# Key projection in halves between the attention heads, with two key pairs in memory

**Trace summary.** The page is one execution under the profiler, slowest core; times in us unless marked ns, Lnnn a source line. Parts: engine busy times, 40 slices in busy tenths (PEclk is TensorE's granted clock), DMA queues, the critical chain, the costliest instruction groups (busy, mean ns, idle before and its releaser), DMA issues.

```text
span 463.9 us, 5518 instructions; the slowest of 8 cores (459.6 to 463.9 us)
## 1 busy us (share of the span) xinstructions
PE 421.7 (91%) x2203; PEld 352.4 (76%) x2203; DVE 340.0 (73%) x435; ACT 241.5 (52%) x295; POOL 18.6 (4%) x16
## 2 busy tenths in 40 slices
PE   1799999998999999999999879988868999999993
PEld 1588887887889999988888768866656777788882
DVE  3887770677895481298206999977989899999865
ACT  3475660634673332257106667643755576687750
POOL 0200000420000000000000230000000000000000
PEclk9999999999999999999999999989989999999998
DMA  7986005000470600092004999874799999999501
GB/s 198 309 257 193 0 1 181 1 0 0 121 247 2 183 1 2 0 260 103 1 0 125 299 303 336 293 233 135 211 324 295 317 338 307 332 311 338 217 0 45
DMA packets 40137, 79.11 MB, mean 171 GB/s; under 512 B 3352, under 2 KB 3752, under 8 KB 40112
## 3 DMA queue, kind: packets, MB, share of 16 engines
q1 hardware_dynamic: 40112, 78.77, 55.0%
HBM read 78.24 MB, written 0.52 MB: 170 GB/s over the span
## 4 chain that ended last, share of the span: by engine, by line
PE 56%; DVE 31%; issue 6%; ACT 4%; DMA 2%; SPq 1%; DVEq 0%; ACTq 0%
PE pair L479 49%; DVE fast L1161 12%; DMA plain<-in_w_in 2%; DVE fast L1413 2%; DVE plain L1278 2%; DVE mx L1461 2%; DVE fast L1412 2%; PE pair L522 2%; DVE plain L1432 2%; PE pair L617 1%; DVE plain L1548 1%; DVE plain L1547 1%; DVE fast L1535 1%; PE pair L734 1%; PE pair L571 1%
## 5 line engine op out<-in xcount | busy, mean ns | idle before, releaser
L479 PE MATMUL pair<-fast 128*128 128x512 f32 (+2 forms) x1656 | 360.4, 375 | 11.9 <-DVE fast L1161 4.3
L479 PEld LDWEIGHTS pair<-fast 128*128 128x128 f32 x1656 | 287.1, 191 | 69.4 <-issue 7.5
L1161 DVE TENSOR_TENSOR fast<-plain,fast 128x2048 fp32r<-128x2048 f32 (+1 forms) x66 | 149.9, 2294 | 12.3 <-ACT fast L886 12.1
L886 ACT CAST fast<-plain 128x2048 fp32r<-128x2048 f32 (+1 forms) x66 | 125.4, 1910 | 48.9 <-PE pair L479 37.6
L920 ACT ACTIVATE plain<-pair,cols 128x128 f32<-128x128 f32 x64 | 23.2, 465 | 10.7 <-PE pair L522 10.5
L1412 DVE CAST fast<-fast 64x512 fp32r<-64x512 f32 x16 | 8.8, 551 | 23.9 <-PE pair L479 23.4
L1063 ACT COPY plain<-pair 128x1024 f32<-128x1024 f32 x4 | 4.1, 1014 | 23.3 <-PE pair L479 23.3
L734 PEld LDWEIGHTS pair<-plain 128*128 128x128 f32 x128 | 15.5, 192 | 0.7
L1266 DVE TENSOR_SCALAR plain<-plain,omlb,lb 128x1024 f32<-128x1024 f32 x4 | 3.2, 812 | 16.9 <-ACT plain L897 16.9
L734 PE MATMUL pair<-plain 128*128 128x64 f32 x128 | 15.1, 271 | 0.0
L891 ACT ACTIVATE rstd<-mv,eps 128x1 f32<-128x1 f32 x10 | 3.1, 310 | 21.2 <-DVE mv L1171 10.1
(11 more groups left out here) (173 smaller groups left out, 351.3 us busy)
## 6 DMA issues: line engine op xcount, KB each, us to landing
plain<-in_w_ff SPq DMA_DIRECT2D x32, 1024.0 KB, 15.9
plain<-in_w_in SPq DMA_DIRECT2D x19, 1024.0 KB, 11.7
plain<-in_w_o SPq DMA_DIRECT2D x4, 1024.0 KB, 16.8
plain<-in_w_pg SPq DMA_DIRECT2D x4, 1024.0 KB, 15.2
plain<-in_x SPq DMA_DIRECT2D x7, 512.0 KB, 14.0
plain<-in_w_in SPq DMA_DIRECT2D x2, 1040.0 KB, 9.7
plain<-in_w_a SPq DMA_DIRECT2D x2, 1024.0 KB, 19.1
plain<-in_w_b SPq DMA_DIRECT2D x2, 1024.0 KB, 15.7
```

Of the source, the lines that this page charges most:

```text
L479: ins = mm(o, stationary, moving, start=first and i == 0, stop=last and i == 2)
L886: nc.scalar.copy(R(w_hi_at(w), n), F(w_lo_at(w), n)).then_inc(w_hi, 1)
L1161: V.tensor_tensor(R(w_lo_at(w), cut), F(w_lo_at(w), cut), R(w_hi_at(w), cut).bitcast(F32), ALU.subtract).then_inc(w_lo_dve, 1)
```

**Timings so far.**

| what | us |
|---|---|
| device time, median of 3 (range) | 467.62 (466.67 to 468.05) |
| the profiled execution's own time | 465.68 |
| span of the profiled core, the slowest of 8 | 463.9 (cores 459.6 to 463.9) |
| PE busy | 421.7 (91%) |
| DVE busy | 340.0 (73%) |
| ACT busy | 241.5 (52%) |
| DMA read from HBM | 78.24 MB |

**Reference program.**

```python
h = layer_norm(x, ln0_g, ln0_b)
proj = jnp.einsum('bsd,dn->bsn', h, w_in[i])
(hg_q, hg_f, hg_i, hg_g, fx_q, fx_k, fx_v, fx_f, gate_a, gate_b) = jnp.split(proj, split_at, axis=-1)
y_a = hgrn2_branch(hg_q, hg_f, hg_i, hg_g, lb, hg_norm_g[i])      # gated linear recurrence, 4 heads of 128
y_b = fox_branch(fx_q, fx_k, fx_v, fx_f, fox_fb[i])               # causal softmax attention, 8 heads of 64,
                                                                  # logits + decay c[t] - c[s]
merged = (jax.nn.sigmoid(gate_a) * jnp.einsum('bsc,cd->bsd', y_a, w_a[i])
          + jax.nn.sigmoid(gate_b) * jnp.einsum('bsc,cd->bsd', y_b, w_b[i]))
mix = jnp.einsum('bsd,de->bse', merged, w_o[i])
h = layer_norm(DEEPNORM_ALPHA * h + mix, ln1_g[i], ln1_b[i])
ff = squared_relu(h @ w_ff1[i]) @ w_ff2[i]                        # 1024 -> 4096 -> 1024
ple = jax.nn.sigmoid(jnp.einsum('bsd,de->bse', h, w_pg[i])) * jnp.einsum('bsp,pd->bsd', p[i], w_p[i])
h = layer_norm(DEEPNORM_ALPHA * h + ff + ple, ln2_g[i], ln2_b[i])
```

**Change tried.** Three halves of the key projection stay ahead of the attention; the other five stand in `beside` of heads 0 to 4, each before that head's half of a gate's projection. The halves leave PSUM one by one (`keys_out`), and the keys of two pairs of heads lie in memory in place of four. From head 2 on, the copy of the high keys into the other 64 partitions is a DMA issued by ScalarE (`keys_move`) in place of two VectorE copies. The memory plan follows: four raw slots for pieces in place of six, two extra slots until the keys' weights, five extra slots from piece 22 (`a`) on that wait for the last key half (`keys_used`), and two more from ff1 on (before: nine extra slots in all, three of them from `a` on and six from ff1 on). The high halves of the keys' weights keep two of the four high slots until then. The rows of the first layer norm are loaded before the keys' weights, those of the second one before ff1. In ff1, the relu moves from VectorE to ScalarE, VectorE multiplies the result by the value in PSUM, and the turning of the hidden values stands behind the whole job instead of in its middle.

```diff
-RAW_SLOTS, HIGH_SLOTS = 6, 4
-
-FF1 = W["ff1", 0]
-SLOT_T2, SLOT_HG, SLOT_XL6, SLOT_X6, SLOT_SG, SLOT_T0 = (RAW_SLOTS + i for i in range(3, 9))
-FREED = {RAW_SLOTS: range(W["a", 0], NW - 8), RAW_SLOTS + 1: range(W["a", 0], W["p"]),
-         RAW_SLOTS + 2: range(W["a", 0], W["p"]), SLOT_T2: range(FF1, NW), SLOT_HG: range(FF1 + 2, NW),
-         SLOT_XL6: range(FF1 + 3, NW), SLOT_X6: range(FF1 + 5, NW), SLOT_SG: range(FF1 + 6, NW),
-         SLOT_T0: range(FF1 + 7, NW)}
+RAW_SLOTS, HIGH_SLOTS = 4, 4
+
+
+LAST_BESIDE_KEYS = W["gb", 0] + 1
+
+SLOT_L0, SLOT_L1, SLOT_XH0, SLOT_XH2, SLOT_XH4, SLOT_XL0, SLOT_XL2, SLOT_HG, SLOT_XH6 = (
+    RAW_SLOTS + i for i in range(9))
+AFTER_KEYS = (SLOT_XH0, SLOT_XH2, SLOT_XH4, SLOT_XL0, SLOT_XL2)
+FREED = {SLOT_L0: range(0, W["fk"]), SLOT_L1: range(0, W["fk"]), SLOT_XH0: range(W["a", 0], NW),
+         SLOT_XH2: range(W["a", 0], NW), SLOT_XH4: range(W["a", 0], NW - 8), SLOT_XL0: range(W["a", 0], NW),
+         SLOT_XL2: range(W["a", 0], NW), SLOT_HG: range(W["ff1", 0] + 1, NW),
+         SLOT_XH6: range(W["ff1", 0] + 5, NW)}
...
+def _high_slots():
+
+    last, found = {}, []
+    for w in range(NW):
+        if w < W["ga", 0]:
+            slot = w % HIGH_SLOTS
+        elif w < W["a", 0]:
+            slot = 2 + w % 2
+        else:
+            slot = (w - W["a", 0]) % HIGH_SLOTS
+        found.append((slot, last.get(slot)))
+        last[slot] = w
+    return found
...
             def load_piece(w):
                 slot, _, before = SLOTS[w]
                 if before is not None:
-                    sp.wait_ge(w_used, before + 1)
-                elif slot == SLOT_T2:
-                    sp.wait_ge(k_high, NFX)
-                    sp.wait_ge(k_low, NFX)
+                    wait_used(sp, before)
+                elif slot in AFTER_KEYS:
+                    sp.wait_ge(keys_used, 1)
                 elif slot == SLOT_HG:
                     sp.wait_ge(sc_done, NFX)
...
-            for n in range(NPAIR):
-                for hf in range(2):
-                    if n == 1:
-                        pe.wait_ge(fq_out, 1)
-                    elif n >= 2:
-                        pe.wait_ge(k_out, n - 1)
-                    ins = feature_job(bank[2 * (n % 2) + hf], W["fk"], n, hf)
-                    if (n, hf) == (NPAIR - 1, 1):
-                        ins.then_inc(w_used, 2)
-                    else:
-                        ins.then_inc(k_done, 1)
-                    if (n, hf) == (0, 0):
-                        pe.wait_ge(fq_out, 1)
-                        for i in range(NPAIR):
-                            ins = turn(bank[7][:, i * P:(i + 1) * P], F(H_FQ + i * P, P), ident[:, :])
-                        ins.then_inc(fq_turned, 1)
-                    elif (n, hf) == (1, 0):
-                        pe.wait_ge(emb_in, 16)
-                        pe.wait_ge(fqt_ready, 1)
-                        pe.wait_ge(q_low, 1)
-                        for i in range(PLE // P):
-                            ins = turn(bank[7][:, i * P:(i + 1) * P], emb[:, i * P:(i + 1) * P], ident[:, :])
-                        ins.then_inc(emb_turned, 1)
+            def keys_half(q):
+
+                n, hf = q // 2, q % 2
+                if q >= 2:
+                    pe.wait_ge(k_out, max(q, 1) if q > 2 else 1)
+                ins = feature_job(bank[1 if q == 1 else 0], W["fk"], n, hf)
+                if q == 2 * NPAIR - 1:
+                    ins.then_inc(keys_used, 1)
+                else:
+                    ins.then_inc(k_done, 1)
+
+            keys_half(0)
+            pe.wait_ge(fq_out, 1)
+            for i in range(NPAIR):
+                ins = turn(bank[7][:, i * P:(i + 1) * P], F(H_FQ + i * P, P), ident[:, :])
+            ins.then_inc(fq_turned, 1)
+            keys_half(1)
+            keys_half(2)
+            pe.wait_ge(emb_in, 16)
+            pe.wait_ge(fqt_ready, 1)
+            pe.wait_ge(q_low, 1)
+            for i in range(PLE // P):
+                ins = turn(bank[7][:, i * P:(i + 1) * P], emb[:, i * P:(i + 1) * P], ident[:, :])
+            ins.then_inc(emb_turned, 1)
...
+                if h >= 2:
+                    pe.wait_ge(k_moved[h % 2], 32 * (h // 2))
...
-            ya_tiles, yb_tiles = flat(H_YAH, H_YAL), flat(X_YBH, X_YBL)
-            pe.wait_ge(k_out, 3)
-            own_job(bank[0], W["ga", 0], 2, own_x)
-            pe.wait_ge(k_out, NPAIR)
+            ya_tiles, yb_tiles = flat(H_YAH, H_YAL), flat(L_YBH, L_YBL)
+            pe.wait_ge(k_out, 2)
+            own_job(bank[1], W["ga", 0], 2, own_x)
 
             def beside(h):
 
+                if h + 3 < 2 * NPAIR:
+                    keys_half(h + 3)
                 if h < 6:
                     name, i = (("ga", 1), ("gb", 0), ("gb", 1))[h // 2]
-                    if h % 2 == 0 and h >= 2:
-                        pe.wait_ge(gx_out, h // 2)
-                    own_job(bank[(h // 2 + 1) % 2], W[name, i] + h % 2, 1, own_x, first=h % 2 == 0, last=h % 2 == 1,
+                    if h % 2 == 0:
+                        pe.wait_ge(gx_out, h // 2 + 1)
+                    own_job(bank[1], W[name, i] + h % 2, 1, own_x, first=h % 2 == 0, last=h % 2 == 1,
                             k0=4 * (h % 2))
                 elif h == 6:
                     pe.wait_ge(ya_hi, 1)
                     pe.wait_ge(ya_lo, 1)
-                    pe.wait_ge(gx_out, 3)
+                    pe.wait_ge(k_out, 2 * NPAIR)
                     own_job(bank[0], W["a", 0], 1, ya_tiles)
...
                 own_job(bank[j % 2], W["ff1", j], 1, h1_tiles, last=False)
+                pe.wait_ge(h1_lo, 2)
+                own_job(bank[j % 2], W["ff1", j] + 1, 1, h1_tiles, first=False, k0=4)
                 if j:
                     turn_hidden(j - 1)
-                pe.wait_ge(h1_lo, 2)
-                own_job(bank[j % 2], W["ff1", j] + 1, 1, h1_tiles, first=False, k0=4)
 
...
+            def keys_out(q):
+
+                n, hf = q // 2, q % 2
+                if q == 2 * NPAIR - 1:
+                    act.wait_ge(keys_used, 1)
+                else:
+                    act.wait_ge(k_done, q + 1)
+                if n >= 2:
+                    act.wait_ge(k_low, 2 * n - 2)
+                nc.scalar.copy(F(T_K + (n % 2) * D + hf * HALF, HALF), bank[1 if q == 1 else 0]).then_inc(k_out, 1)
+
             def keys_high(h):
 
-                act.wait_ge(k_out, h // 2 + 1)
+                act.wait_ge(k_out, 2 * (h // 2) + 2)
                 if h >= 2:
                     act.wait_ge(sc_done, h - 1)
                 rows = head_rows(h)
-                nc.scalar.copy(R(KEYS[h % 2])[rows, :], F(T_K + (h // 2) * D)[rows, :]).then_inc(k_high, 1)
-
-            for n in range(NPAIR):
-                if n == NPAIR - 1:
-                    act.wait_ge(w_used, W["fk"] + 2)
-                else:
-                    act.wait_ge(k_done, 2 * n + 2)
-                nc.scalar.copy(F(T_K + n * D), pair[n % 2][:, :]).then_inc(k_out, 1)
-                if n == 0:
-                    act.wait_ge(emb_turned, 1)
-                    nc.scalar.copy(embh[:, :], bank[7][:, 0:PLE]).then_inc(emb_hi, 1)
-                    keys_high(0)
-                    keys_high(1)
-            weights_high(16, 17)
+                nc.scalar.copy(R(KEYS[h % 2])[rows, :], F(T_K + (h // 2) % 2 * D)[rows, :]).then_inc(k_high, 1)
+
+            def keys_move(h):
+
+                act.wait_ge(k_high, h + 1)
+                for hf, at in enumerate(KEYS_LOW[h % 2]):
+                    cols = slice(hf * HALF, (hf + 1) * HALF)
+                    act.dma_start(R(at, HALF)[head_rows(h + 1), :].bitcast(F32),
+                                  R(KEYS[h % 2])[head_rows(h), cols].bitcast(F32)).then_inc(k_moved[h % 2], 16)
+
+            keys_out(0)
+            keys_out(1)
+            keys_high(0)
+            keys_high(1)
+            keys_out(2)
+            act.wait_ge(emb_turned, 1)
+            nc.scalar.copy(embh[:, :], bank[7][:, 0:PLE]).then_inc(emb_hi, 1)
+            weights_high(16)
...
                 A(F(T_PROB[h % 2]), pair[1][:, :], ACT.Exp, bias=nmx[:, h % 2:h % 2 + 1],
                   accum_out=psm[:, h:h + 1]).then_inc(p_ready, 1)
+                if h in (2, 4, 6):
+                    gate_out(h // 2)
+                if h <= 4:
+                    weights_high(17 + h)
+                if h + 3 < 2 * NPAIR:
+                    keys_out(h + 3)
                 if h + 2 < NFX:
                     keys_high(h + 2)
-                if h in (2, 4, 6):
-                    gate_out(h // 2)
-                if h == 0:
-                    weights_high(18)
+                    keys_move(h + 2)
+                if h == EARLY_HEADS - 1:
+                    weights_high(22, 23, 24)
                 if h == EARLY_HEADS:
                     yb_high(0, EARLY_TILES)
-                weights_high(19 + h)
+                if h >= EARLY_HEADS:
+                    weights_high(19 + h)
 
 
             yb_high(1, LATE_TILES)
```

(97 more changed lines are left out.)

58 lines of the change are left out of this document (30 added, 28 removed).

**Estimate beforehand.** TensorE was taken as the bound before the attention, VectorE in the loop over the heads and ff1. About 5.5 us from the loop and 2 from ff1 made 7.5, less one for new waits: 461.0 us, range 457.0 to 466.5.

**Outcome.** The kernel now needs 1.1% more time.

The changed kernel takes 471.34 us (median; 470.82 to 472.56) beside 467.28 us for the kernel before in the same comparison: a ratio of 1.0111, with an interval of 1.0089 to 1.0134. It is about 1% slower. The profiled execution has a span of 469.3 us on its slowest core (462.1 to 469.3 over the cores), where the one before had 463.9.

A forecast was written before the change was run, and what follows sets the result against it.

The forecast's parts named there:

- About 5.5 us were to be gained by the end of the loop: Loop over the heads: 6 to 7 us at head 5's maximum, copies saved in heads 6 and 7, less waits for splits.
- new waits: Whole kernel: one us taken off the summed gain of about 7.5 us for waits the change might add.
- Head 0's scores start at about 224.5 us: Ahead of the attention: with 120 matmuls moved, head 0's scores start at 218.9 + 5.5 = 224.5 us instead of 252.2.
- A head with a key half costs about 11.9 us: Loop over the heads: TensorE needs 5.55 us for the half and 6.4 for the rest, above VectorE's 7.4.
- Heads 5 and 6 may wait 1 to 3 us for the split of a late piece: End of the loop: pieces 22 and on load only after the last key half, near 277 to 279 us.
- a saving of 0.8 us a head: Heads 6 and 7: each saves some 0.8 us of VectorE copies.
- The stages behind the loop pass a gain or a loss on: Behind the loop: stages bound by VectorE and TensorE in turn should pass on the about 5.5 us left at its end.
- Eight blocks of ff1 give 2 us, as the relu leaves VectorE: ff1: a block takes 6.32 us, paced by VectorE; without the relu TensorE's about 6.0 us set it.
- The strongest way to the other side: From 279 us on: slower piece loads or queued key moves make heads 6, 7 and ff2's end wait; about 470 us.

**Why the prediction was wrong.**

It was wrong in direction and outside its range: 461.0 us (457.0 to 466.5) were forecast, and the kernel took 471.34 against 467.28 before.

**The main cause.** The change takes five halves of the key projection, 27.7 us of TensorE work, out of the place where they covered something. In that place VectorE and ScalarE work through a serial chain: the sums of the forget gates, the rounding, the splits of weight pieces, the low halves of the keys. Before the change TensorE had four PSUM banks to write key halves into and never felt it. After it, the third half reuses the first one's bank, and the copy that frees the bank stands in ScalarE's program behind a wait for that chain. TensorE stood for 5.6 us, its clock fell to half (24 matmuls took 7.78 us, where 5.55 is their time at full clock; 5.6 and 2.2 make the 7.8 us lost up to the turning after the third half), and piece 16, whose load waits for piece 14's use, came late too. With only the two copies put ahead of that wait, TensorE's wait fell from 5.6 to 0.3 us, and everything from head 1 to the layer norm ahead of ff1 came 6.0 us earlier (350.5 to 344.5 us at the norm's output). That is more than the 4.1 us by which the changed kernel is slower. In whole spans, over all executions and on cores with a mean granted clock of 0.968 or more, the changed kernel has a median of 465.8 us beside 461.4 for the kernel before on its chip, and with the copies moved it has 460.1 beside 461.6. So at full clock this one edit turns the sign.

The distance to the forecast has three parts. About 5.5 us were to be gained by the end of the loop and passed on, and the norm's output came 8.7 us late: 14.2 us apart. Moving the copies gives 6.0 us there, holding GpSimd's two operations 2.7 more, and another order around weight piece 22 in heads 5 to 7 a further 5.4, together 14.1. With only the first two the norm's output comes at 341.8 us, just where the kernel before has it. The part in ff1 gave 4.8 us instead of 2, and 1 us had been taken off the gain for new waits: 14.2 - 2.8 - 1.0 = 10.4, and the time was missed by 10.3.

Step by step:

- *Head 0's scores start at about 224.5 us, since 120 matmuls are taken away in front of them.* This step failed. They start at 233.6 us (median of the cores; 236.3 on the slowest). The prediction took it as a property of the place that TensorE works without a gap there, when this came of the cover that was taken away, and asked neither which bank the third half needs nor what its copy stands behind. Of the 10.4 us between 250.9 - 27.7 = 223.2 and 233.6, 7.8 are lost between the keys' start and the turning after the third half; the other 2.7 are the next point. Even with the copies in a better place and GpSimd's work held, the scores start at 226.3 us and not at 223.2. On the slowest core of that kernel TensorE still waits 0.3 us for the copy, 0.7 us for a split on VectorE and 1.1 us right before the scores, which start at 227.6 us, just after VectorE's last preparation of keys and queries (227.4). So about 2 of the 3.1 us belong to the two engines' chain, and these edits don't give them back.
- *Loading and use of the layer norm's rows* weren't in the sum at all: a term put at nothing without a reason. Moved ahead of the keys, they let GpSimd run its two operations of 2.38 and 2.42 us in the middle of a chain on VectorE, where two subtractions of 0.42 us took 2.51 and 2.57 us and ended with GpSimd's. This put the kernel 2.7 us late before any changed work on TensorE. With GpSimd held until the levels were done, the subtraction took 0.43 us again, and 2.1 us came back at the start of the keys. In the kernel before the same operations held VectorE inside the loop over the heads, so the cost was moved and not made. The Trainium skill ("SBUF — State Buffer", "SBUF: two separate sides") says that a VectorE operation with two SBUF inputs and a GpSimd operation that reads SBUF exclude each other for the whole instruction; this trace agrees: 2.51 us beside GpSimd's 2.38.
- *A head with a key half costs about 11.9 us.* Right: from head 1's scores to head 5's it takes 48.0 us, 12.0 a head, and TensorE is busy in 52.89 of the loop's 53 us.
- *Heads 5 and 6 may wait 1 to 3 us for the split of a late piece.* Right that they wait, but too small, and for another reason. From head 5's scores to head 7's it takes 20.0 us, against 16.6 before, where the prediction had left a saving of 0.8 us a head. The reason it gave, the late load of piece 22, is the lesser one. With ScalarE splitting piece 22 ahead of the next keys and their move, and VectorE splitting one piece to a head instead of two in head 5, the stretch falls to 15.4 us with the load as late as it was.
- *The stages behind the loop pass a gain or a loss on.* Right: the delay at head 7 (8.5 us) is 8.7 us at the norm's output, and the 6.0 us that the copies give arrive there whole.
- *Eight blocks of ff1 give 2 us, as the relu leaves VectorE.* Right in mechanism, too small. A block went from 6.32 to 5.96 us; over seven periods that is 2.5 us. (The prediction's own terms, 8 times 6.32 less 6.0, make 2.6 and not 2.) The rest comes at the start of ff1, where the relu no longer stands behind four splits on VectorE. From the norm's output to the last turning it takes 54.1 us in place of 58.9, and 54.8 with this part alone in the kernel before.
- *The strongest way to the other side* was said to be a queue of loads or of the keys' moves at the end of the loop. It isn't what happened: ff2 runs its 228 matmuls in 52.44 us, as before (52.45), and the largest loss lies ahead of the loop.

The sum closes: +2.7 (GpSimd), +7.8 (third half), -27.7 + 22.4 in heads 0 to 4 (59.7 us from head 0's scores to head 5's, where they took 37.3), +3.4 in heads 5 and 6, +0.2 to the norm, -4.8 in ff1, together +4.0, and the spans' medians differ by 4.2 us. Heads 0 to 4 hold about 1.5 us for piece 16, the difference between 11.7 and 10.2 us from head 0's scores to head 1's without and with the copies moved.

What stays open: a whole time of the kernel with only the copies moved on a chip that grants the full clock in ff1, for which there are only the spans of single cores. On one that grants 0.82 there, it took 478.69 us against 476.95 for the kernel before. From full-clock cores to cores with a mean of 0.93 to 0.95 the span grows by 13.0 us in this kernel and by 10.5 in the one before; that this comes from TensorE being the bound of ff1 now is argued, since the kernel before was not traced on that chip. The times that hold GpSimd's share rest on single executions.

**What to carry to other kernels.**

Work that is moved into a bound engine's gaps leaves a gap where it stood. Before moving it, list what the other engines do under it, in the order of their own programs, and ask of each result that the next piece of work needs (a free bank, a split weight, a piece's slot) which instruction stands in front of the one that releases it: the wait of 5.6 us was a copy whose input had been ready for some 11 us and which stood behind an unrelated wait. And what moves along with a change of the memory plan, such as a small load and the GpSimd work that it releases, has to be placed as well. The changed kernel was 1.1% slower than the one before on one chip; with two copies, one GpSimd wait and the order of the splits in heads 5 to 7 changed, it was 1.7% faster than it on another. A change of several parts should also be timed part by part: the part in ff1 alone took the span of full-clock cores from 461.6 to 458.4 us, and the changed kernel with the copies and GpSimd mended stood at 457.1, so up to there the moved key halves were worth about 1 us.

**What the runs showed of the hardware.**

- Two subtractions on VectorE of 0.42 us each, started 0.16 us and 2.6 us after GpSimd's first operation, took 2.51 and 2.57 us and ended just after GpSimd's own (157.57 after 157.28, 160.06 after 159.78 us). That fits two holds for a whole instruction each, and not a slowing in proportion.
- A wait of 5.6 us on TensorE (217.3 to 222.9 us on the slowest core, after a stretch without a gap) came with a granted clock of 0.5, the lower of its two levels (1.2 against 2.4 GHz), for 6.8 us in every core (from 220.3 us there), and the 24 matmuls behind the wait took 7.78 us instead of 5.55. The Trainium skill ("TensorE: Matmul & The Clock Gate", "What's actually happening") has the clock gated by how busy TensorE has been; the trace agrees: 1.00 through the stretch without a gap, and 0.5 from within the wait on. The wait cost 2.2 us more than its own length, and with the copies moved, the fall at this place was gone.
- One chip granted 0.81 to 0.82 from 355 to 358 us on in one kernel and from about 346 us on in another, to the end of ff2, where another chip granted 1.00 to almost the same kernels. From the norm's output to the last turning in ff1 they took 61.2 and 60.8 us, where kernels with the same ff1 took 54.1 to 54.8 at full clock.
